# The norm of x between two blocks: sixteen VectorE operations or eight on GpSimd

## Chip, cores and metric

The kernel runs on one core of one Trainium2 chip. The metric is the device time of one execution in microseconds (us); the time of a kernel is the median of its runs.

## What is computed

Two transformer-like blocks follow one another on a stream `x` of 256 tokens by 2048 features. The first block (Hyena and SSD mixers, then an MLP) ends with an RMS norm, and what comes out is the stream of the second block, which begins with a norm of its own and an input projection:

```python
def first_block(...):
    ...
        x = x + g2 * sqrelu_mlp(hl2, w_mlp1[i], w_mlp2[i])
    return rmsnorm(x, final_norm_w)

def second_block(x, mem, norm_mix_g, w_in, ...):
    h = x
    for i in range(DEPTH):
        hn = rms_norm(h, norm_mix_g[i])
        proj = hn @ w_in[i]
        ...
        h = h + y @ w_out[i]
```

So the normed `x` is needed twice: inside the projection `hn @ w_in`, and much later as the stream to which `y @ w_out` is added. All is float32.

## The kernel before, in words

`x` lies in SBUF as `core.x`, 128 partitions by 16 feature tiles (KD = 16) by 256 tokens (T = 256).

**A linear stage** (`linear_stage`) multiplies a weight matrix by a tile of activations. An output tile is four quarters, each of four 128x128 weight blocks. For each quarter SyncE loads the weights into a ring, ScalarE rounds them to `core.hi` (`make_hi`, L204), VectorE subtracts to get `core.lo` (`make_lo`, L211), and TensorE multiplies both (`products`, L1098). There are four slots of hi and lo, so VectorE can be at most four quarters, one output tile, ahead of TensorE; when it falls behind by more than what lies ready, TensorE stands still. After a tile ScalarE copies half of the PSUM sum (L1000), VectorE adds the other half (L1063) and here also multiplies by a scale (L1068).

**The second input projection** is the stage `in2` in `second_block`: three layers of eight tiles, 24 tiles in all. Its weights are applied to the stream before the norm, and the norm comes in late: `LateNorms` finds two factors per token while the first tiles run. `in2_scale` is multiplied onto each output tile (L1068). `in2_first`, the inverse root of the first block's final norm, is found by a reciprocal after the third tile (L590, `inverse(dve, 1)`), which adds the second increment to the semaphore `late.scaled`. The middle layer has a sigmoid on ScalarE between L1068 and a copy on VectorE (L2954, L2955).

**Work beside the tiles.** A `Beside` object adds work of its own to the stage. `MixerSetup` prepares the second mixer's constants. On GpSimd (`issue`, L2074 to L2081) it issues one load, clears `s5.c`, waits, and issues 16 small loads from GpSimd's own DMA queue. On VectorE, `after_split` puts pieces of two generators (`vector_first`, `vector_second`) between the `make_lo` operations, by a count of columns; the second begins with quarter 48 of the stage, between whose `make_lo` and the next three stand two products of 512 elements (L2137), a sum (L2142) and then a reciprocal (L2144). On ScalarE, after the sigmoid of tile 10 (tiles counted from 0), three activations need two other tables (L2093 to L2096). `MixerInput`, which the diff touches, extends it: its `after_tile` runs on VectorE after each tile, and after tiles 4 to 19 multiplies one feature tile of `x` by its gain column (`final1`) and by `in2_first` in one operation (L2927). After the stage all engines meet at the end of the block; `x` is read again in the stage `mix2_out`, some 200 us later.

Each engine works in program order. GpSimd's program in this stage is `issue` alone. A `Chain` (`core.pool`, `core.dve`) makes the engine wait after an operation until it is complete.

Of the kernel before, what the change touches and what calls it, by code (L numbers as in the profile page):

```python
# [27 lines left out]
ALU = mybir.AluOpType  # L28
# [4 lines left out]
T = 256  # L33
TT = T // P
D = 2048
KD = D // P
# [51 lines left out]
def spread(ap, axis, n):  # L88

    v = ap.unsqueeze(axis)  # L90
    shape = list(v.shape)
    shape[axis] = n
    return v.broadcast_to(shape)
# [332 lines left out]
class Beside:  # L426
# [4 lines left out]
    def issue(self, pool):  # L431
        pass
# [16 lines left out]
    def after_tile(self, dve, n):  # L449
        pass  # L450
# [2463 lines left out]
class MixerInput(MixerSetup):  # L2914


    def __init__(self, core, s5, sb, late):
        super().__init__(core, s5, sb)
        self.late, self.first_rstd = late, late.first

    def after_tile(self, dve, n):
        if n == 2:
            self.late.inverse(dve, 1)
        if 4 <= n < 4 + KD:
            k = n - 4
            x = self.core.x[:, k, :]
            dve.scalar_tensor_tensor(x, x, self.core.prm["final1"][:, k:k + 1], self.first_rstd, ALU.mult, ALU.mult)  # L2927


def second_block(core, out, in2, in2_space):  # L2930
# [257 lines left out]
```

How the kernel before makes its waits and increments, by code:

```python
    def wait(self, eng, n):  # L102
        eng.wait_ge(self.sem, self.base + n)
# [8 lines left out]
    def step(self, eng, ins):  # L112
        ins.then_inc(self.sem, 1)
        self.n += 1
        eng.wait_ge(self.sem, self.n if self.i is None else self.i * self.per + self.n)
# [63 lines left out]
def stream(core, sp, w, count, next_w, first, base):  # L180
    rounds = count // RING
    if rounds > 1:
        with sp.Fori(0, rounds - 1) as i:
            for s in range(RING):
                sp.wait_ge(core.split, i * (2 * RING) + (base + 2 * s + 2))
                sp.dma_start(core.ring[:, s], core.block(w, i * RING + (first + RING + s))).then_inc(core.landed[s], 16)
    for s in range(RING):
        sp.wait_ge(core.split, base + 2 * (count - RING + s) + 2)
        if next_w is not None:
            sp.dma_start(core.ring[:, s], core.block(next_w[0], next_w[1] + s)).then_inc(core.landed[s], 16)
# [2 lines left out]
def make_hi(core, act, g, i, per, base):  # L197
    slot, at = g // 2 % RING, g % 2 * QUARTER
    if g % 2 == 0:
        act.wait_ge(core.landed[slot], i * (2 * per) + 16 * (base // 8 + g // 8 + 1))
    act.wait_ge(core.multiplied, i * per + (base + g + 1))
    act.activation(core.hi[:, g % SLOTS], core.ring[:, slot, at:at + QUARTER], ACT.Copy).then_inc(core.rounded, 1)
# [2 lines left out]
def make_lo(core, dve, g, i, per, base):  # L207
    slot, at = g // 2 % RING, g % 2 * QUARTER
    dve.wait_ge(core.rounded, i * per + (base + g + 1))
    dve.tensor_tensor(core.lo[:, g % SLOTS], core.ring[:, slot, at:at + QUARTER],
```

## Time and profile before

| what | us |
|---|---|
| median of 3 runs | 4068.04 |
| lowest and highest of them | 4067.47 and 4069.42 |
| the profiled execution, its own time | 4078.27 |
| its span, first to last instruction | 4076.4 |
| TensorE busy | 3808.1 |
| VectorE busy | 2763.2 |
| ScalarE busy | 2103.1 |
| GpSimd busy | 278.9 |
| stage `in2`, about | 1600 to 1756 |

The profile is of one execution. PE is TensorE, DVE VectorE, ACT ScalarE, POOL GpSimd and SP SyncE; L211 is line 211 of the kernel. In a timeline row stand the start, the time taken, the engine, the line, the operation and, in brackets, how long the engine had been idle before it and what released it. The time of one instruction runs from its start to its end, and holds what it waits once it has started. The page gives for the whole program which engine is busy; for this change the stretch from 1600 to 1756 us is read by itself.

### The profile page before, as it was taken

The page shows a single profiled execution, that of the slowest core. Times are in us where ns is not written, and L with a number is a line of the kernel's source. Part 1 is how long each engine was busy: PE and PEld are TensorE (multiplying, and loading weights), DVE is VectorE, ACT ScalarE, POOL GpSimd, SP SyncE. Part 2 cuts the span into 40 slices and gives each one's busy share as a digit, 9 for nine tenths or more (in the row PEclk, how much of TensorE's full clock was granted, in tenths as well). Part 3 has the DMA queues.
Part 4 walks back from the last instruction along what each step waited for, and adds up shares of the span by engine and source line. Part 5 has one row for each costly group of instructions (what it writes and reads, how often), then busy time and mean ns, then how long its engine had stood idle before and what let it go on. Part 6 is the DMA issues. An engine that isn't in the chain of part 4 may idle for free. (4 is left out here: it accounts for less than half of the span.)

```text
span 4076.4 us, 66074 instructions
## 1 busy us (share of the span) xinstructions
PE 3808.1 (93%) x22128; PEld 3146.1 (77%) x22128; DVE 2763.2 (68%) x5248; ACT 2103.1 (52%) x3953; POOL 278.9 (7%) x317
## 2 busy tenths in 40 slices
PE   7899997879999999996899998999879999999998
PEld 2466765768888888764788787888768888888887
DVE  3554346778886667896865575778786676666667
ACT  1443332556665556575454444555685555555554
POOL 4011100000000003041100000000000000000000
PEclk9999999989999999998999998999999999999999
DMA  9786770347776665531556454666417766666665
GB/s 346 284 297 238 258 251 0 93 149 210 210 211 197 190 186 181 168 114 56 179 173 183 144 165 142 212 215 207 150 50 221 224 205 188 190 187 189 189 185 162
DMA packets 204822, 753.82 MB, mean 185 GB/s; under 512 B 23859, under 2 KB 23892, under 8 KB 202708
## 3 DMA queue, kind: packets, MB, share of 16 engines
q1 hardware_dynamic: 176020, 647.07, 51.7%
q0 software_dynamic: 27168, 98.93, 6.8%
q10 hardware_dynamic: 1440, 5.24, 0.3%
q8 instruction: 120, 1.97, 0.2%
q14 instruction: 74, 0.61, 0.0%
HBM read 725.99 MB, written 25.17 MB: 184 GB/s over the span
## 5 line engine op out<-in xcount | busy, mean ns | idle before, releaser
L211 DVE TENSOR_TENSOR weights_lo<-ring,weights_hi 128x512 fp32r<-128x512 f32 x2240 | 1530.8, 697 | 978.8 <-ACT weights_hi L204 967.0
L204 ACT ACTIVATE weights_hi<-ring 128x512 fp32r<-128x512 f32 x2240 | 1398.3, 630 | 1396.4 <-PE ps L1098 1332.5
L1098 PE MATMUL ps<-expert_parts,weights_hi 128*128 128x512 f32 x4224 | 1460.0, 394 | 12.6 <-DVE expert_parts L1051 7.4
L1098 PE MATMUL ps<-expert_parts,weights_lo 128*128 128x256 f32 x4224 | 1141.5, 280 | 0.0
L1098 PEld LDWEIGHTS ps<-expert_parts,weights_hi 128*128 128x128 f32 x4224 | 779.1, 189 | 174.9 <-issue 14.9
L1098 PEld LDWEIGHTS ps<-expert_parts,weights_lo 128*128 128x128 f32 x4224 | 797.3, 189 | 21.4
L1098 PE MATMUL ps<-in_parts,weights_hi 128*128 128x512 f32 x1408 | 495.4, 398 | 27.2 <-PEq L836 15.9
L1098 PE MATMUL ps<-in_parts,weights_lo 128*128 128x256 f32 x1408 | 381.9, 281 | 0.0
L1098 PE MATMUL ps<-hidden,weights_hi 128*128 128x512 f32 x1024 | 351.5, 392 | 0.6 <-DVE weights_lo L211 0.6
L1098 PEld LDWEIGHTS ps<-in_parts,weights_hi 128*128 128x128 f32 x1408 | 261.9, 190 | 86.7 <-issue 26.9
L1098 PE MATMUL ps<-hidden,weights_lo 128*128 128x256 f32 x1024 | 276.0, 280 | 0.0
L1098 PE MATMUL ps<-h_parts,weights_hi 128*128 128x512 f32 x704 | 266.0, 406 | 8.1 <-PEq L703 8.1
L1098 PEld LDWEIGHTS ps<-in_parts,weights_lo 128*128 128x128 f32 x1408 | 267.2, 190 | 7.8
L1098 PEld LDWEIGHTS ps<-hidden,weights_hi 128*128 128x128 f32 x1024 | 187.8, 188 | 38.5 <-DVE weights_lo L211 0.9
L1098 PEld LDWEIGHTS ps<-hidden,weights_lo 128*128 128x128 f32 x1024 | 192.4, 188 | 5.4
L1098 PE MATMUL ps<-h_parts,weights_lo 128*128 128x256 f32 x704 | 193.2, 283 | 0.0
L1098 PEld LDWEIGHTS ps<-h_parts,weights_hi 128*128 128x128 f32 x704 | 133.6, 190 | 68.0 <-issue 41.3
L1098 PE MATMUL ps<-att_parts,weights_hi 128*128 128x512 f32 x512 | 176.1, 393 | 4.1 <-PEq L914 2.4
L389 PE MATMUL ps<-ada_ring,silu_c 128*32 128x512 f32 x688 | 115.3, 621 | 31.3 <-DMA ada_ring<-in_w_ada 31.3
L1098 PEld LDWEIGHTS ps<-h_parts,weights_lo 128*128 128x128 f32 x704 | 133.8, 190 | 8.9
L1098 PE MATMUL ps<-att_parts,weights_lo 128*128 128x256 f32 x512 | 138.0, 280 | 0.0
L1098 PEld LDWEIGHTS ps<-att_parts,weights_hi 128*128 128x128 f32 x512 | 94.0, 188 | 23.6 <-DVE weights_lo L211 2.7
(506 smaller groups left out, 4671.5 us busy)
## 6 DMA issues: line engine op xcount, KB each, us to landing
ring<-in_w_mlp SPq DMA_DIRECT2D x256, 512.0 KB, 3.7
ring<-in_w_u SPq DMA_DIRECT2D x256, 512.0 KB, 4.1
ring<-in_w_v_tab SPq DMA_DIRECT2D x256, 512.0 KB, 4.2
ada_ring<-in_w_ada POOLq DMA_DIRECT2D x124, 512.0 KB, 6.2
ring<-in_w_mix SPq DMA_DIRECT2D x88, 512.0 KB, 5.4
ring<-in_w_out SPq DMA_DIRECT2D x64, 512.0 KB, 3.6
ada_ring<-in_w_ada SPq DMA_DIRECT2D x48, 512.0 KB, 7.2
ring<-in_w_in SPq DMA_DIRECT2D x48, 512.0 KB, 4.0
```

Of the source, the lines that this page charges most:

```text
L204: act.activation(core.hi[:, g % SLOTS], core.ring[:, slot, at:at + QUARTER], ACT.Copy).then_inc(core.rounded, 1)
L211: dve.tensor_tensor(core.lo[:, g % SLOTS], core.ring[:, slot, at:at + QUARTER], core.hi[:, g % SLOTS].bitcast(F32), ALU.subtract).then_inc ...
L389: mm = pe.matmul(self.core.ps[32 * j:32 * j + 32, self.bank(part), :], self.cond[:, k, :], place[:, (j % 2) * BANK:(j % 2 + 1) * BANK], st ...
L1098: mm = pe.matmul(out, part[:, g % SLOTS, k, :], moving, start=at == 0 and part is core.hi, stop=last and part is core.hi)
```

## The change

VectorE's sixteen operations on `x` go. In their place GpSimd, once it has issued its loads, waits until `in2_first` is there, and then takes `x` four feature tiles at a time: it multiplies them in place by `in2_first` (the same 256 numbers for each of the four tiles) and then in place by the gains (one number for each feature tile, over its 256 tokens). That is four rounds of two operations, each of 128 partitions by 1024 elements, and each waits for the one before. `spread` makes a view with one axis of step 0.

```diff
@@ class MixerInput(MixerSetup)
         self.late, self.first_rstd = late, late.first
 
+    def issue(self, pool):
+        super().issue(pool)
+        core, late = self.core, self.late
+        pool.wait_ge(late.scaled.sem, late.scaled.base + 2)
+        for k in range(0, KD, 4):
+            x = core.x[:, k:k + 4, :]
+            core.pool.step(pool, pool.tensor_tensor(x, x, spread(self.first_rstd, 1, 4), ALU.mult))
+            core.pool.step(pool, pool.tensor_tensor(x, x, spread(core.prm["final1"][:, k:k + 4], 2, T), ALU.mult))
+
     def after_tile(self, dve, n):
         if n == 2:
             self.late.inverse(dve, 1)
-        if 4 <= n < 4 + KD:
-            k = n - 4
-            x = self.core.x[:, k, :]
-            dve.scalar_tensor_tensor(x, x, self.core.prm["final1"][:, k:k + 1], self.first_rstd, ALU.mult, ALU.mult)
```

## Rows read from the trace of the kernel before

**Rows 1.** The page: busy us, share of the span, instructions.

```profile
PE 3808.1 (93%) x22128; PEld 3146.1 (77%) x22128; DVE 2763.2 (68%) x5248; ACT 2103.1 (52%) x3953; POOL 278.9 (7%) x317
```

**Rows 2.** Windows: length, busy time by engine, TensorE's granted clock, DMA share, GB/s.

```profile
1630.00:1660.00 30.00, 30.00 (x174) 26.15 (x173) 23.71 (x43) 16.49 (x29) 4.53 (x7) 1.00 0.71 208
1660.00:1690.00 30.00, 24.61 (x123) 20.92 (x122) 21.42 (x37) 16.62 (x30) 1.60 (x3) 0.89 0.48 139
```

**Rows 3.** L2927 by source (ns min/median/max), then two neighbours of VectorE's timeline.

```profile
L2927 DVE SCALAR_TENSOR_TENSOR x<-x,params,in_first x16: 476/479/480, 1636.0 to 1733.6; 128x256 f32<-128x256 f32 x16
...
1684.67 0.48 DVE L2927 SCALAR_TENSOR_TENSOR x<-x,params,in_first 128x256 f32<-128x256 f32 x1
1685.07 2.48 DVE L211 TENSOR_TENSOR weights_lo<-ring,weights_hi 128x512 fp32r<-128x512 f32 x4
```

**Rows 4.** Timeline of TensorE, 1670 to 1730: all its rows with idle time.

```profile
1675.96 0.72 PE L1098 MATMUL ps<-in_parts,weights_hi 128*128 128x512 f32 x1 [2.85 <-DVE weights_lo L211]
...
1685.90 0.47 PE L1098 MATMUL ps<-in_parts,weights_hi 128*128 128x512 f32 x1 [2.54 <-DVE weights_lo L211]
...
1705.46 0.47 PE L1098 MATMUL ps<-in_parts,weights_hi 128*128 128x512 f32 x1 [0.96 <-DVE weights_lo L211]
1713.97 0.50 PE L1098 MATMUL ps<-in_parts,weights_hi 128*128 128x512 f32 x1 [1.22 <-DVE weights_lo L211]
1718.82 0.47 PE L1098 MATMUL ps<-in_parts,weights_hi 128*128 128x512 f32 x1 [0.35 <-DVE weights_lo L211]
1725.65 0.47 PE L1098 MATMUL ps<-in_parts,weights_hi 128*128 128x512 f32 x1 [0.98 <-DVE weights_lo L211]
```

**Rows 5.** Timelines, 1600 to 1780: three rows of GpSimd, one of VectorE.

```profile
1601.29 2.68 POOL L2075 MEMSET s_cc<- 128x3072 f32 x1
...
1666.91 0.63 POOL L2081 DMA_DIRECT2D s_cc<-in_s_c  x1 [3.62 <-issue]
...
1770.65 2.41 DVE L2375 TENSOR_TENSOR_SCAN mix_v<-s_r,mix_bt 128x256 f32<-128x256 f32 x4
...
1773.14 4.57 POOL L2231 TENSOR_TENSOR mix_os<-mix_v,mix_trig 128x2048 f32<-128x2048 f32 x1 [105.60 <-DVE mix_v L2375]
```

**Rows 6.** Timeline of GpSimd, first stage: a two-tensor sum, and a square.

```profile
54.36 1.27 POOL L767 TENSOR_TENSOR xbc<-xbc 128x512 f32<-128x512 f32 x1
...
69.78 1.89 POOL L763 TENSOR_TENSOR xbc<-xbc_ctx 128x1024 f32<-128x1024 f32 x1
```

**Rows 7.** Timelines: GpSimd and VectorE near 1943, near 50, and VectorE at 1775.

```profile
1942.35 7.01 POOL L881 TENSOR_TENSOR mem_squares<-mem 128x4096 f32<-128x4096 f32 x1 [84.73 <-DMA mem<-in_mem]
...
1943.05 6.87 DVE L211 TENSOR_TENSOR weights_lo<-ring,weights_hi 128x512 fp32r<-128x512 f32 x1 [0.63 <-ACT weights_hi L204]
...
49.99 2.05 DVE L1493 TENSOR_TENSOR filt_taps<-filt_taps 128x1024 f32<-128x1024 f32 x1
...
51.04 2.13 POOL L767 TENSOR_TENSOR xbc<-xbc 128x512 f32<-128x512 f32 x1
...
1775.16 2.29 DVE L2361 TENSOR_TENSOR ps<-ps,mix_trig 128x2048 f32<-128x2048 f32 x1
```

**Rows 8.** Timeline of VectorE, 1668 to 1680.

```profile
1668.20 0.69 DVE L211 TENSOR_TENSOR weights_lo<-ring,weights_hi 128x512 fp32r<-128x512 f32 x1 [0.66 <-ACT weights_hi L204]
...
1669.26 0.42 DVE L1068 TENSOR_TENSOR in_sums<-in_sums,in_scale 128x256 f32<-128x256 f32 x1
...
1675.12 0.69 DVE L211 TENSOR_TENSOR weights_lo<-ring,weights_hi 128x512 fp32r<-128x512 f32 x1 [4.27 <-ACT weights_hi L204]
...
1677.06 0.68 DVE L2137 TENSOR_TENSOR s_t<-s_rep 128x512 f32<-128x512 f32 x1
...
1679.72 3.35 DVE L2144 RECIPROCAL s_inv<-s_inv 128x512 f32<-128x512 f32 x1
```

**Rows 9.** Timeline of ScalarE, 1669 to 1677.

```profile
1669.72 0.42 ACT L2954 ACTIVATE in_sums<-in_sums 128x256 f32<-128x256 f32 x1 [1.28 <-DVE in_sums L1068]
...
1674.48 2.17 ACT L204 ACTIVATE weights_hi<-ring 128x512 fp32r<-128x512 f32 x4
```

## The prediction

> **What bounds the kernel now.** I began with the page's busy times: TensorE is busy 3808 of 4076 us and GpSimd 279 [rows 1], so work moved to GpSimd looks free. That is an average, and the change lives in one stage. The windows of that stage show two regimes [rows 2]: from 1630 to 1660 TensorE is busy all 30.00 us at granted clock 1.00, and nothing VectorE sheds there can be gained; from 1660 to 1690 it is busy 24.61 us, at 0.89 of its clock. So I read TensorE's waits [rows 4]. There are six between 1670 and 1730, all for `weights_lo` from VectorE (L211): 2.85 + 2.54 + 0.96 + 1.22 + 0.35 + 0.98 = 8.9 us. From 1675 to about 1726 VectorE, with the generator's work between its tiles, sets the pace; after that TensorE does again.
>
> **What is removed.** Sixteen operations on VectorE, 0.48 us each, overlapped with the next one so that the following L211 starts 0.40 us later [rows 3]. The first seven (tiles 4 to 10) and the last two lie where VectorE waits for others anyway: worth nothing, and no cover is needed once they are gone. Seven (tiles 11 to 17) lie in the stretch that VectorE paces: at most 7 x 0.40 = 2.8 us. But TensorE can take back only what it stood still for. One lies between the reciprocal and the wait that ends at 1685.90: 0.4. Then three come before 1705.46, and of 1.2 us only the 0.96 of that wait can be had. At 1713.97 VectorE is 1.6 us earlier in sum; that wait can shrink by all 0.64 more (total 1.60). At 1718.82 0.35 more (1.95), at 1725.65 0.45 more, as VectorE is by then 2.4 us earlier. Sum 2.4 + 0.4 = **-2.8 us**: all seven, in the end.
>
> **What is added: its length.** Eight GpSimd operations of 1024 elements with two SBUF operands. None of that size and kind is in the trace. A sum of 512 took 1.27 us [rows 6], a product of 2048 4.57 [rows 5]: (4.57 - 1.27) / 1536 is 2.15 ns an element, so 1024 take about 2.36 us (an estimate from these two). A square of 1024, one tensor read as both operands, took 1.89 [rows 6]; that is the lower end, because the repeated operands may be cheaper to read. Upwards I allow 3.0, since a view with step 0 in the innermost axis is nowhere in the trace. I take 2.36, because two different tensors are read. With 0.08 between two operations they are some 20 us in all.
>
> **What is added: when.** GpSimd's queue holds, in order, the load and the clearing of 1601, the sixteen small loads, then the new wait and the eight operations. The wait is for the reciprocal after tile 2, which the first L2927 at 1636.0 already used [rows 3], and nothing stands behind the operations until 1773. The last load is issued from 1666.91 to 1667.54, and an operation can start right behind an issue, as the clearing does at 1601.29 [rows 5]. So the eight start at about 1667.6, beside tiles 10 to 14. No DMA moves; SyncE's queue is untouched. The reader of `x` comes 200 us later.
>
> **What is added: whom it holds up.** This is the term that decides. An L211, 0.69 us else, took 6.87 us from 1943.05 to 1949.92; GpSimd's square of 4096 elements ran from 1942.35 to 1949.36 [rows 7]. So a VectorE operation that reads two tensors in SBUF waits until GpSimd's whole operation is over, then runs 0.56 us. It is mutual: at 49.99 VectorE took 2.05 us over 1024 elements, ending at 52.04, and the GpSimd sum begun at 51.04 took 2.13 in place of 1.27, the 1.00 it had to wait less what starting costs [rows 7]. They alternate, one for one. An operation that reads PSUM is spared: L2361, 2.29 us for 2048 elements, lay wholly inside a GpSimd product [rows 5, 7]. In `in2` L1063 is spared; L211, L1068 and the generator's products are not.
>
> **The walk.** GpSimd operations are G1 to G8, 2.36 us each, a VectorE operation let in between them 0.6 (0.4 for 256 elements). Starts and ends of before are [rows 8, 9].
> G1 runs to 1669.96; the L211 of 1668.20 ends at 1670.57 (TensorE has weights until 1673, no loss). G2 waits for it and ends at 1672.9; L1068 ends at 1673.3, before at 1669.68. ScalarE's sigmoid waits for L1068, and behind it in its queue are the two table loads and the sine, 4.76 us until the next four roundings begin: 1678.1 in place of 1674.48. G3 to 1675.7, G4 to 1678.1 and G5 to 1680.5 hit an idle VectorE. L211 of quarter 48, before at 1675.12, is released by ScalarE at 1678.7, waits for G5 and ends at 1681.1. G6 to 1683.5, product to 1684.1; G7 to 1686.5, second L211 to 1687.1; G8 to 1689.4, second product to 1690.0. Before, that product ended at 1677.74: VectorE is **12.3 us** late, and as it paced TensorE from here (the next wait of before is that of 1685.90, for what follows the reciprocal of 1679.72), TensorE is as late. Nothing gives it back: VectorE paces the stage to 1726, and TensorE is never idle from then on.
>
> **Sum.** 12.3 - 2.8 = +9.5 us. By 1.89 us an operation the same walk gives about +8.8 - 2.8 = +6; by 3.0 us each of the eight adds up to 0.64 more, about 5 us, less where VectorE idles: +14. The sum is made against the profiled execution, 4078.27 us with span 4076.4, which lies 10.2 us above the median of 4068.04; the terms do not depend on that, and I put the difference on the median: 4077.5.
>
> **Rivals.**
> *A, the lock costs less* (G operations near 1.9 us, or more of them falling in the 4.3 us in which VectorE idles before 1675.12): +4 to +8, 4072 to 4076. For it: G3 to G5 already fall there. Against: of the eight, five find VectorE with work.
> *B, not slower: GpSimd runs beside VectorE unhindered.* The place is the same eight operations, the price nothing, and what is left is the -2.8: 4065.2. It decides if operands repeated with step 0 leave VectorE its access, or if VectorE mostly reads PSUM, as in the next stage, where GpSimd's products cost it little. Against it stands the 6.87 us of a plain L211 [rows 7]. The Trainium skill, SBUF — State Buffer, section "SBUF: two separate sides", states that GpSimd and a VectorE operation with two SBUF inputs exclude each other for the whole instruction; the trace agrees, with the 6.87 us.
> *C, it starts later or holds longer.* If the first product starts at 1671 to 1673.5, fewer of the eight fall in VectorE's idle time. From 1671.0, two pass free, then six alternate with L211s, products and the sum: the fourth L211 ends at 1694.4 where before it ended at 1679.80, +14.6, less 2.8: +11.8, 4079.9. With GpSimd at 3 us, 4082. If TensorE's clock besides stays low (the first matmul behind the 2.85 us wait took 0.72 us, those behind short waits 0.47 [rows 4]), a few us more: up to 4087.
> *D, fetching code.* One more delay ahead of the first product would be that GpSimd has to fetch the routine for it, after sixteen loads and a clearing; from 1673.5 the same alternation over all of VectorE's backlog gives about +12, 4080. Against it: the product of 1773.14 started within 0.1 us of the end of the scan that released it (1770.65 + 2.41), though the clearing and the sixteen loads were the last that GpSimd had done [rows 5]. The Trainium skill, GPSIMD Engine Reference, section "Instruction dispatch", gives about 6 us for the first call of a freshly loaded routine; this row shows none.
> That the change doesn't do what it says I leave at nothing: after the last load there is nothing else GpSimd could do.
>
> **How the numbers follow.** Forecast (+8 to +11): 0.42. A: 0.27. B: 0.06. C: 0.20. D: 0.05. 0.2% of this kernel, about what a measurement can tell from no change, is 8.1 us. Faster by that much is beyond even all sixteen operations (16 x 0.48 = 7.7 us), so 0.02 for what I don't see. Slower: forecast, C and D, less what lies below 8.1: 0.63. Same: 0.35. The range leaves out B and the far end of C: 4070 to 4086.
>
> **What would show it.** L2927 gone; eight GpSimd rows from about 1667.6 to 1690, 2.3 to 2.4 us apart from waits; L211 and L2137 rows of 2 to 3 us in that stretch; L1068 of tile 10 about 2 us; a wait of TensorE of some 8 us in place of 2.85, with more waits of 3 to 4 us before 1700; the waits after 1715 nearly gone; the end of the stage about 9.5 us later, and everything after it only shifted. L211 at 0.69 us beside GpSimd would prove B. A start of GpSimd far from 1667.6, or products not near 2.36 us, would break the size, not the sign.

## The result and the profile after

| | us |
|---|---|
| median before, 6 runs | 4068.39 (4067.47 to 4069.42) |
| median after, 6 runs | 4082.65 (4080.64 to 4088.66) |
| ratio, with its 95% interval | 1.0032 (1.0021 to 1.0043) |
| same two kernels, measured again: 26 and 8 runs | 4071.93 and 4080.19; ratio 1.0024 (1.0014 to 1.0034) |
| the profiled execution after, and its span | 4081.43 and 4079.4 |

The change makes the kernel slower by 8 to 14 us, by the measurement one takes. Several runs of the kernel before in later measurements lay 5 us and more to either side of its median, so a difference of a few microseconds has to be read in the traces, stage by stage. The two profiled executions lie only 3.2 us apart, for one because the one before reached this stage 9.85 us later (1601.29 against 1591.44). I take a stage from its first clearing on GpSimd (L2075) to the next stage's first operation on VectorE (a clearing of `mix_c`, L2349).

The page after, busy times [rows 1 before]:

```profile
PE 3812.1 (93%) x22128; PEld 3147.7 (77%) x22128; DVE 2768.1 (68%) x5232; ACT 2103.5 (52%) x3953; POOL 295.7 (7%) x325
```

VectorE has sixteen instructions fewer and is 5 us busier: what was taken off it came back as time in which its other instructions stood. The windows of the whole stage `in2`, first before, then after. The columns are the length, then TensorE, weight loads, VectorE, ScalarE and GpSimd, TensorE's granted clock, DMA share and GB/s:

```profile
1601.29:1756.50 155.21, 142.26 (x778) 121.82 (x777) 118.09 (x207) 78.12 (x141) 13.80 (x17) 0.97 0.59 175
```

```profile
1591.44:1758.79 167.35, 147.28 (x778) 124.75 (x776) 125.35 (x191) 78.14 (x141) 32.14 (x26) 0.91 0.54 162
```

The stage takes 12.1 us more. TensorE's waits for `weights_lo` in it, from the view of waits (total, count, longest), before and after:

```profile
PE ps L1098 <- DVE weights_lo L211: 10.4, 7, 2.9
```

```profile
PE ps L1098 <- DVE weights_lo L211: 17.6, 9, 4.1
```

7.2 us more of waiting and 5.0 us more of being busy (147.28 against 142.26), with the granted clock at 0.91 in place of 0.97, are the 12.1, to rounding. The 5.0 are for the most part no cost of their own: they lie in a stretch in which TensorE waits for VectorE after every quarter. GpSimd's timeline after, from the last load on [rows 5] (L2927 and L2928 are its two new lines here):

```profile
1661.61 0.63 POOL L2081 DMA_DIRECT2D s_cc<-in_s_c  x1 [4.52 <-issue]
1662.25 2.38 POOL L2927 TENSOR_TENSOR x<-x,in_first 128x1024 f32<-128x1024 f32 x1
1664.71 1.89 POOL L2928 TENSOR_TENSOR x<-x,params 128x1024 f32<-128x1024 f32 x1
1666.68 2.70 POOL L2927 TENSOR_TENSOR x<-x,in_first 128x1024 f32<-128x1024 f32 x1
1669.46 2.22 POOL L2928 TENSOR_TENSOR x<-x,params 128x1024 f32<-128x1024 f32 x1
...
1679.62 2.22 POOL L2928 TENSOR_TENSOR x<-x,params 128x1024 f32<-128x1024 f32 x1
```

and VectorE's beside it [rows 8]:

```profile
1665.26 1.89 DVE L211 TENSOR_TENSOR weights_lo<-ring,weights_hi 128x512 fp32r<-128x512 f32 x1 [4.66 <-ACT weights_hi L204]
1667.07 2.86 DVE L2137 TENSOR_TENSOR s_t<-s_rep 128x512 f32<-128x512 f32 x1
1669.96 2.27 DVE L211 TENSOR_TENSOR weights_lo<-ring,weights_hi 128x512 fp32r<-128x512 f32 x1
1672.15 2.86 DVE L2137 TENSOR_TENSOR s_t<-s_rep 128x512 f32<-128x512 f32 x1
...
1680.12 2.27 DVE L211 TENSOR_TENSOR weights_lo<-ring,weights_hi 128x512 fp32r<-128x512 f32 x1
1682.31 3.34 DVE L2144 RECIPROCAL s_inv<-s_inv 128x512 f32<-128x512 f32 x1
```

The rows show the alternation: one GpSimd operation, one of VectorE, in turn, each waiting for the other. Alone a product takes GpSimd 2.38 us with `in_first` and 1.89 with the gain columns; the 2.70 and 2.22 hold the wait for one VectorE operation. Two products and two VectorE operations take 5.08 us (1669.96 to 1675.04), where VectorE alone went through three such operations in 1.94 us, 1675.12 to 1677.06 [rows 8]. The reciprocal starts 90.87 us after the stage's first clearing, before 78.43: 12.4 us late, all of it from those rows. Then 0.75 us are added at TensorE: behind the wait that follows the reciprocal its products take 0.63 us in place of 0.39 for 5.2 us (to 1693.6) (granted clock 0.50 from 1681.44 to 1691.44), in the kernel before for 3.7 us. About 1.0 is won back to the end.

Counted from that first clearing to the first operation of the norm at the end (L328) the program took 2478.6 us after and 2465.7 before; two further traces of before gave 2469.2 and 2469.3, two of after 2478.5 and 2475.7 (below). By the medians of the three each, 2478.5 and 2469.2, that is +9.3 us.

### The profile page after: what moved, and what is told of

It is laid out like the page before. It is cut to its first block and busy times, and to the rows that moved or that the text cites. A ratio compares the mean times of both kernels' runs of the same rounds, so it can differ in the third digit from the quotient of the medians.

```text
span 4079.4 us, 66067 instructions
## 1 busy us (share of the span) xinstructions
PE 3812.1 (93%) x22128; PEld 3147.7 (77%) x22128; DVE 2768.1 (68%) x5232; ACT 2103.5 (52%) x3953; POOL 295.7 (7%) x325
## 5 line engine op out<-in xcount | busy, mean ns | idle before, releaser
L211 DVE TENSOR_TENSOR weights_lo<-ring,weights_hi 128x512 fp32r<-128x512 f32 x2240 | 1537.8, 700 | 972.0 <-ACT weights_hi L204 960.6
L1098 PE MATMUL ps<-expert_parts,weights_hi 128*128 128x512 f32 x4224 | 1458.6, 394 | 12.3 <-DVE expert_parts L1051 7.1
```

The costliest lines, as they stand in the source:

```text
L211: dve.tensor_tensor(core.lo[:, g % SLOTS], core.ring[:, slot, at:at + QUARTER], core.hi[:, g % SLOTS].bitcast(F32), ALU.subtract).then_inc ...
L1098: mm = pe.matmul(out, part[:, g % SLOTS, k, :], moving, start=at == 0 and part is core.hi, stop=last and part is core.hi)
```

## Experiments

All lengths of the stage are from one trace of each kernel, since its median moves by several us for reasons ahead of the stage; the ratio of the medians stands beside them. The differences are against the 155.21 us of the first trace of before; two more traces of it, further down, lie within 0.14 us of that.

### Removal alone, addition alone

`no_norm`: the kernel before without its L2927.

```diff
-        if 4 <= n < 4 + KD:
-            k = n - 4
-            x = self.core.x[:, k, :]
-            dve.scalar_tensor_tensor(x, x, ...)
```

> Leaves out the norm's multiplication of x altogether: neither VectorE's sixteen operations nor GpSimd's eight. The gain of the removal by itself. By the prediction's step it is -2.8 us. By what the changed kernel's trace shows (in the sigmoid tiles L211 now waits 0.22 us for ScalarE's rounding, which comes after the sigmoid) it is only -1 to -1.5: some 0.1 a tile in tiles 11 to 15, 0.4 in tiles 16 to 18. If added work on GpSimd is what costs, this kernel is nowhere slower than before.

Stage 154.19 us: -1.0. Median 4067.3 against 4071.93, ratio 0.9990 (0.9982 to 0.9999). TensorE's waits for `weights_lo` come to 9.4 us in place of 10.4. Why not -2.8 is seen in two rows of the sigmoid tiles, VectorE's timeline after (`no_norm` has the same wait of 0.23 us there):

```profile
1687.05 0.29 DVE L2960 COPY proj<-in_sums 128x256 f32<-128x256 f32 x1 [0.48 <-ACT in_sums L2959]
1687.56 2.50 DVE L211 TENSOR_TENSOR weights_lo<-ring,weights_hi 128x512 fp32r<-128x512 f32 x4 [0.23 <-ACT weights_hi L204]
```

The next L211 needs a rounding that ScalarE begins only after the sigmoid. L2927 had filled 0.40 us between the copy and that L211; without it VectorE waits 0.23 us, and L211 starts only 0.10 us sooner behind the copy (0.51 against 0.61). VectorE looked fully busy there, but it was running level with ScalarE. Of the six waits of [rows 4] the last four became 0.81, 1.15, none and 0.58 us: 0.75 of the 1.0 us comes from the last two, by when the tiles have no sigmoid any more.

`added_only`: the changed kernel with VectorE's L2927 back, and GpSimd's eight products on an unused tile, behind one clearing of it.

```diff
+        core.pool.step(pool, pool.memset(self.scratch[:, 0:4, :], 1.0))
...
-            x = core.x[:, k:k + 4, :]
+            x = self.scratch[:, 0:4, :]
...
```

> Keeps VectorE's sixteen operations as before and adds GpSimd's eight operations, at the same place in its queue, but on the tile conv, which nothing uses in this stage (one clearing of 1024 elements, about 1 us, stands ahead of them). The cost of the addition by itself. If the eight operations hold VectorE up one for one, it is +13 to +15 us in the stage: the 12.4 us seen before the reciprocal, plus 0.4 to 1 for L2927's that must wait too, less nothing. If cost and gain simply add, added_only plus no_norm give the changed kernel within 1.5 us. If it were x itself (its place in memory, shared with the stage) that makes VectorE wait, this kernel costs nothing.

Stage 166.85 us: +11.6, a little under the expected 13 to 15; ratio 1.0033 (1.0021 to 1.0045). It is not `x` that VectorE waits for. Where L1068 and VectorE's product on `x` waited they took 2.15 and 2.18 us. With the removal's -1.0 that makes +10.6: within 1.5 us of the changed kernel's first trace (+12.1), as expected, but 3.2 above a later trace, `after_again` (+7.4), whose loads end as early as here, 61.2 us into the stage. Cost and gain don't simply add: the sixteen operations, when they stay, are held up too. The one after tile 9 alone took 2.18 us in place of 0.48, and the four L211 behind it 10.20 us, in `after_again` 8.55.

### Reading or only working

`clears`: in place of the products ten clearings of 2048 elements. The norm's multiplication is left out.

```diff
-        for k in range(0, KD, 4):
-            x = core.x[:, k:k + 4, :]
-            core.pool.step(pool, pool.tensor_tensor(x, x, spread(self.first_rstd, 1, 4), ALU.mult))
-            core.pool.step(pool, pool.tensor_tensor(x, x, spread(core.prm["final1"][:, k:k + 4], 2, T), ALU.mult))
+        for k in range(10):
+            core.pool.step(pool, pool.memset(self.scratch[:], 1.0))
```

> In place of the eight products GpSimd clears the tile conv ten times, 2048 elements each: some 18 to 19 us in a chain at the same place in its queue, so the same load on GpSimd, the same steps and the same writes to SBUF, but no reads. Leaves out the norm's multiplication of x. If what holds VectorE up is two engines reading SBUF, L211 stays at 0.69 us and the time is that of no_norm (-1 to -1.5 us). If it is any GpSimd instruction of that length, L211 takes 2 us and more again and the time is that of the changed kernel, +10 or more.

Stage 156.52 us: +1.3, where -1 to -1.5 was expected; ratio 0.9996 (0.9987 to 1.0005). Its timelines, GpSimd, then VectorE:

```profile
1649.07 18.64 POOL L2927 MEMSET conv<- 128x2048 f32 x10
```

```profile
1656.77 0.69 DVE L211 TENSOR_TENSOR weights_lo<-ring,weights_hi 128x512 fp32r<-128x512 f32 x1 [3.85 <-ACT weights_hi L204]
1657.38 0.69 DVE L2137 TENSOR_TENSOR s_t<-s_rep 128x512 f32<-128x512 f32 x1
...
1666.11 1.75 DVE L2959 COPY proj<-in_sums 128x256 f32<-128x256 f32 x1 [0.48 <-ACT in_sums L2958]
1667.78 2.48 DVE L211 TENSOR_TENSOR weights_lo<-ring,weights_hi 128x512 fp32r<-128x512 f32 x4
```

GpSimd is as busy as in the changed kernel (31.77 us in the stage against 32.14), in chained steps, and L211 takes its 0.69 us beside it. So GpSimd must read SBUF to hold up an operation with two SBUF operands. The expected -1 to -1.5 was missed by 2.3 us against `no_norm` for another reason: the copy of a sigmoid tile, one SBUF operand at 256 elements in 0.29 us, waited for the clearings twice and took 1.10 and 1.75 us. That agrees with the Trainium skill, SBUF — State Buffer, section "SBUF: two separate sides": VectorE operations in a two-port mode exclude any GpSimd operation, those with two SBUF inputs only a reading one. In which mode the copy runs the trace doesn't say; it waited, and L211 didn't.

What the two waits cost is read from the rows behind them. The first cost nothing: the reciprocal starts 78.5 us into the stage in both. The second made TensorE's next wait for L211 3.63 us in place of 2.48, and behind it TensorE's products took 0.63 us for 5.9 us in place of 3.7, so that it is busy 1.16 us longer in the stage (143.43 against 142.27).

### Where the eight stand

`between_loads`: one operation behind each of the last eight small loads. `n` counts the loads, and the wait for `late.scaled` stands ahead of the first one.

```diff
+    def after_load(self, pool, n):
...
+        k = 4 * ((n - 8) // 2)
+        x = core.x[:, k:k + 4, :]
+        by = spread(core.prm["final1"][:, k:k + 4], 2, T) if n % 2 else spread(self.first_rstd, 1, 4)
+        core.pool.step(pool, pool.tensor_tensor(x, x, by, ALU.mult))
```

> The changed kernel with the eight operations put one behind each of the last eight small loads, so that they run in the 2 to 5 us in which GpSimd otherwise waits to issue the next load, one in some 4 us, all in a stretch in which TensorE sets the pace and VectorE is busy some 20 of 30 us. If each operation only takes VectorE away for its own length, VectorE's four quarters of lead cover it: stage 154 to 157 us, as before or 1 us less. If each operation costs about the same wherever it stands (7.5 to 12.1 us by eight, 0.9 to 1.5 each), the stage takes 162 us or more again. The loads end no more than 2 us later.

Stage 162.24 us: +7.0; ratio 1.0032 (1.0021 to 1.0042). The lead covered only part of it. TensorE's timeline, three of its waits in a stretch where the kernel before has none:

```profile
1638.36 0.48 PE L1098 MATMUL ps<-in_parts,weights_hi 128*128 128x512 f32 x1 [1.25 <-DVE weights_lo L211]
...
1646.67 0.47 PE L1098 MATMUL ps<-in_parts,weights_hi 128*128 128x512 f32 x1 [1.98 <-DVE weights_lo L211]
...
1662.09 0.48 PE L1098 MATMUL ps<-in_parts,weights_hi 128*128 128x512 f32 x1 [2.41 <-DVE weights_lo L211]
```

`late_start`: one line more, a wait until tile 20's quarters are reached.

```diff
+        pool.wait_ge(core.split, self.quarters + 80)
```

> The changed kernel with GpSimd's eight operations held back until the quarters of tile 20 are being split, some 130 us into the stage, where TensorE sets the pace and the generator's work is over. Two operations and the two of VectorE let in between take 5.08 us in the changed kernel's trace, so eight take 20.3 us; in them VectorE does eight operations that read SBUF twice, for which it would need 9.0 us (five a tile of 5.61). It falls 11.3 us behind, has some 4.2 us of lead, and the removal gives 1 back: +5 to +8 us in the stage. If only VectorE's full stretch (tiles 11 to 17) made the operations costly, the stage takes 154 to 156 us.

Stage 164.29 us: +9.1, above the +5 to +8; ratio 1.0031 (1.0019 to 1.0043). The size was missed because VectorE was held up for longer than the 11.3 us expected: it is busy 127.26 us in the stage, against 112.89 in `no_norm` with the same instructions, so 14.4. In `between_loads` it is 127.46, so 14.6. Of these 10.1 and 8.05 us reached the stage's end (against 154.19 in `no_norm`). An idle third of VectorE's time was cover for part of them only: it stands idle in pieces of 0.65 us between the quarters, and an L211 that takes 2.5 us (four took 10.26 in `late_start`) is followed by the ones queued behind it.

`half`: GpSimd does tiles 0 to 7 of `x`, VectorE 8 to 15.

```diff
-        for k in range(0, KD, 4):
+        for k in range(0, KD // 2, 4):
...
+        if 4 + KD // 2 <= n < 4 + KD:
...
```

> GpSimd does tiles 0 to 7 of x in four operations, VectorE keeps tiles 8 to 15 beside output tiles 12 to 19, as before. If the operations held VectorE up independently it costs half: 3.8 to 6 us in the stage. If the first ones fall where VectorE has lead or waits for ScalarE, it costs less than half, 1 to 4 us, the more so when the loads end early (61 us into the stage rather than 70).

Stage 160.26 us: +5.05, about half, not less; ratio 1.0020 (1.0011 to 1.0030).

### Shorter operations

`single_tiles`: 32 operations of 256 elements for the same work. The two products behind these lines have the same factors, for one feature tile.

```diff
-        for k in range(0, KD, 4):
-            x = core.x[:, k:k + 4, :]
+        for k in range(KD):
+            x = core.x[:, k, :]
...
```

> GpSimd does the same products a tile at a time: 32 operations of 256 elements (0.7 us each, some 22 us in sum) in place of 8 of 1024. If what counts is the time for which GpSimd reads while VectorE wants to, VectorE is again held up for 12 us or more and the stage takes 161 us or more; since the two alternate, GpSimd's work stretches over 35 us and more, into VectorE's full stretch. If it is the length of a single wait that hurts, with VectorE's lead covering short ones, waits of 0.7 us cost nothing and the stage takes 154 to 157 us.

Stage 160.16 us: +4.95, between the two expectations; ratio 1.0012 (1.0003 to 1.0021). The windows of the stage:

```profile
1594.99:1755.15 160.16, 143.51 (x778) 122.50 (x776) 119.81 (x191) 77.82 (x141) 40.48 (x49) 0.96 0.56 169
```

VectorE is busy 119.81 us, against 112.89 in `no_norm` with the same instructions: held up 6.9 us, where the changed kernel's is held up 125.35 - 112.89 = 12.5 (11.5 and 11.7 in two further traces). The two still alternate, but GpSimd's work, which now stretches over 29 us, also falls into the reciprocal, the PSUM operations and the short gaps:

```profile
1674.48 0.94 POOL L2928 TENSOR_TENSOR x<-x,params 128x256 f32<-128x256 f32 x1
...
1679.97 0.61 POOL L2928 TENSOR_TENSOR x<-x,params 128x256 f32<-128x256 f32 x1
```

```profile
1674.87 1.10 DVE L2142 TENSOR_TENSOR s_inv<-s_t 128x512 f32<-128x512 f32 x1
1676.00 1.10 DVE L211 TENSOR_TENSOR weights_lo<-ring,weights_hi 128x512 fp32r<-128x512 f32 x1
1677.03 3.34 DVE L2144 RECIPROCAL s_inv<-s_inv 128x512 f32<-128x512 f32 x1
```

While both want SBUF an operation of VectorE takes 1.10 us in place of 0.69; during the reciprocal, which reads one operand, neither waits (3.34 and 0.61 us).

### The two kernels again, for the start and the next stage

> The changed kernel once more. In its first trace the stage in2 ended 12.1 us later than before, counted from the stage's start, and the whole rest of the program from that start on took 12.9 us more; the median rose by 14.3 us, with runs from 4080.6 to 4088.7. If the stage carries the cost, this trace shows 11 to 13 us in the stage again and +12 to +15 in the median. If what comes behind the stage (the next one took 2.4 us longer, with TensorE slower at its start) is a cost of its own that only some executions have, the next stage is at 0 to 1 us here and the runs again spread by several us.

> The kernel before once more, for one trace. It shows how far the stage in2 (155.2 us from its first clearing to the next stage's) and the next stage (103.5 us to its last product) come out the same in another execution. If the 2.4 to 3.0 us that the next stage took longer in all four kernels with work on GpSimd is theirs, it is 103 to 104 us here too; if it is a matter of how TensorE's clock happens to stand when the stage begins, it can be 106 here.

> The kernel before for a third trace, for the stage behind in2. So far that stage took 103.4 us twice in this kernel, 102.7 to 103.5 in three variants and 105.8 to 106.5 in five, always with TensorE's granted clock at 0.50 instead of 0.66 in its first 10 us. If that is the kernel's doing, it is 103.4 here again; if it is chance, 106 can come here too.

> The changed kernel for a third trace. VectorE's instructions take 11.5 to 14.5 us more in the stage than without the norm's multiplication (12.4 and 11.7 so far), whenever GpSimd starts. How much reaches the stage's end depends on where it starts: 167 us for the stage if the loads end 70 us into it, 162 to 163 if they end at 61. The next stage is at 105.8 to 106.5 if its clock is this kernel's doing, else at either value.

| trace | loads end, us into the stage | stage in2 | next stage |
|---|---|---|---|
| before, three traces | 65.6, 61.4, 61.4 | 155.2, 155.3, 155.4 | 103.5, 103.4, 103.5 |
| after | 70.2 | 167.35 | 105.8 |
| after_again | 61.2 | 162.67 | 106.3 |
| after_third | 61.2 | 162.41 | 103.4 |
| no_norm | 65.5 | 154.19 | 102.7 |
| added_only | 61.2 | 166.85 | 106.4 |

(The column of the loads is the start of the last of them, that of the next stage runs to its first closing product, L2381.) `after_again` missed what was expected of it: the stage cost 7.4 us, not 11 to 13, the median rose by 8.3, not 12 to 15, and the next stage was 2.9 us longer again, not 0 to 1. `after_third` came out at its expected 162 to 163: VectorE was busy 124.42 us, held up 11.5, as in `after_again` (124.59, 11.7). So in this kernel the length for which VectorE is held up hardly varies (11.5 to 12.5), but what reaches the end does (7.2 to 12.1). VectorE's timeline in `after_third`:

```profile
1658.73 2.20 DVE L1068 TENSOR_TENSOR in_sums<-in_sums,in_scale 128x256 f32<-128x256 f32 x1
...
1662.76 8.55 DVE L211 TENSOR_TENSOR weights_lo<-ring,weights_hi 128x512 fp32r<-128x512 f32 x4
...
1671.68 1.67 DVE L1068 TENSOR_TENSOR in_sums<-in_sums,in_scale 128x256 f32<-128x256 f32 x1
1673.82 1.87 DVE L2960 COPY proj<-in_sums 128x256 f32<-128x256 f32 x1 [0.48 <-ACT in_sums L2959]
1678.77 0.69 DVE L211 TENSOR_TENSOR weights_lo<-ring,weights_hi 128x512 fp32r<-128x512 f32 x1 [3.08 <-ACT weights_hi L204]
1683.37 3.35 DVE L2144 RECIPROCAL s_inv<-s_inv 128x512 f32<-128x512 f32 x1
```

Most of the eight fall on tiles 9 and 10, where VectorE has gaps of its own to give. L1068 of tile 10 ends 76.95 us into the stage, before at 68.39 [rows 8]: 8.6 us late, and ScalarE's table loads behind it as late. The last products fall into VectorE's wait for them and cost nothing; the reciprocal starts 8.5 us late. In the trace after, with loads to 70.2, only the first two fell into that wait and the other six on a VectorE that paced TensorE: all 12.4. The late start came once in three traces and was not set on purpose, so the link between start and cost is read from the rows. When the loads end varies in the kernel before as well, from 61.4 to 65.6.

The next stage is open. Its first ten us in windows, `after_again`, then `before_again`:

```profile
1750.31:1760.31 10.00, 6.93 (x64) 4.56 (x68) 9.93 (x8) 7.43 (x23) 0.00 (x0) 0.51 0.79 316
```

```profile
1744.14:1754.14 10.00, 6.15 (x81) 4.17 (x85) 9.93 (x8) 7.44 (x23) 0.00 (x0) 0.66 0.79 317
```

TensorE's granted clock over them is 0.51 or 0.66 of full speed; between the two levels of 1.2 and 2.4 GHz (0.5 and 1) that is the low one nearly throughout, or a change to the high one on the way. What it did before is the same in both: busy at a clock of 1.00 to the stage's end, then 2.50 us of waiting for the block. The low value came in six of nine kernels or traces with added GpSimd work (two of the three of after, and `added_only`, `clears`, `half` and `single_tiles`), and in none of the five without. The next stage took 105.8 to 106.4 us in those six and 102.6 to 103.5 in the other eight traces: some 2.4 to 3 us. `after_third` shows that it doesn't have to come with the change; whether the change makes it likelier isn't settled.

### A version to set against both

`two_a_tile`: VectorE does the work as before, but two tiles of `x` beside each of output tiles 4 to 9, 19 and 20.

```diff
-        if 4 <= n < 4 + KD:
-            k = n - 4
+        if 4 <= n < 10 or 19 <= n < 21:
+            for k in (2 * (n - 4), 2 * (n - 4) + 1) if n < 10 else (2 * (n - 19) + 12, 2 * (n - 19) + 13):
...
```

> No GpSimd: VectorE's sixteen operations of the kernel before, moved out of its full stretch: two each after output tiles 4 to 9, two each after 19 and 20, none after 10 to 18. If those in tiles 11 to 18 cost the 1.0 us that leaving them all out gave back (154.2 against 155.2), and two in one tile are covered where TensorE sets the pace, the stage takes 154.2 to 154.5 us: a gain of 0.7 to 1.0 us, too small to be told in the median. If a second operation a tile isn't covered, the stage takes 155 to 158.

Stage 154.18 us, the same as with the work left out: -1.0 to -1.2 against the three traces of before. Two operations a tile were free here, where TensorE sets the pace. The median, 4069.88 against 4070.63, ratio 0.9995 (0.9986 to 1.0004), can't show it.

## Why the prediction was right, step by step

The sign and the mechanism held. The size, +9.5 us, held more loosely: the first median rose by 14.3 us, above the forecast's own band of +8 to +11 and inside the range, the second by 8.3. In the traces the stage took 12.1 us more once, which is case C, and 7.4 and 7.2 twice, which is the size of case A; +9.3 for the rest of the program, by the medians of three traces, lies near the forecast partly because errors cancelled.

- **The lock, one for one**: right. Rows of 1.89 to 2.86 us for L211 and L2137, alternating, in the trace after; `clears` shows that it takes a GpSimd that reads, `added_only` that the tile doesn't matter. Rival B is out.
- **The length**: 2.36 us for each was right for the products with `in_first` (2.38) and too long for those with the gains (1.89, my lower end). The step-0 innermost axis made the operation cheaper, not dearer.
- **The start**: I put it at 66.3 us into the stage, on one trace; it was 70.8 in the trace after and about 61.8 in two others. Right behind the last issue, as assumed (1661.61 + 0.63, then 1662.25), and with no fetching of code: rival D is out. The scatter is that of the loads and was not to be had from one trace. The late start was case C, for which 11.8 us were forecast net; 12.1 came.
- **The walk**: 12.3 us at the second product; 12.4 were measured, with shorter products and a later start. The walk itself, with tile 10's L1068 and ScalarE's tables held up first, is not what that trace shows: there GpSimd began behind L1068. It is what the two early starts show, with 8.6 us at L1068 in place of my 3.6, the last products free, and the reciprocal 8.5 us late in place of 12.3. So the agreement of 12.3 and 12.4 is luck.
- **The removal** is the term that failed: "at most 7 x 0.40 = 2.8 us ... all seven, in the end". It is 1.0 us (`no_norm`). I read a full VectorE as an independent one. In the sigmoid tiles L211 also waits for ScalarE, and the gap left by L2927 shows as a wait of 0.23: 0.10 us a tile was to be had there, not 0.40.
- **"Nothing gives it back"**: within the stage right but for the 1.0 of the removal, and TensorE's low clock added 0.75 in the first trace, which my sum left out. But the next stage took 2.4 to 2.9 us more in two of three traces, which I had as unchanged.
- **What would show it**: a wait of some 8 us was not there; in the first trace it came as four, of 4.05, 2.09, 2.15 and 2.15, then 3.03; in `after_third` there was one of 6.53 us, where the walk was nearer to what I had drawn. Of the last three waits of [rows 4], 1.22, 0.35 and 0.98, there remained 1.15 and 0.58; I had them nearly gone.

## What to carry to other kernels

Before a tile operation goes to GpSimd, look not at GpSimd's load but at what VectorE does meanwhile: if its operations read two SBUF tensors, GpSimd's time is taken from VectorE's, and an engine with a third of its time idle in short pieces hides only part of waits of 2 us. If it must go there, short operations held VectorE up for less time than long ones (6.9 us against 11.5 to 12.5; the stage cost 4.95 against 7 to 12), and reading is most of what costs: clearings cost 2.3. An operation taken off an engine that looks full is worth its time only if the next one on that engine isn't waiting for another as well; leave it out once and measure, which here gives 1.0 us where I had 2.8.

## What the runs showed that I had not expected

- GpSimd's product with a view that repeats one number over 256 elements takes 1.89 us for 1024 elements, as long as its square of one tensor [rows 6]; with two tensors read in full it is 2.38.
- A GpSimd clearing holds up VectorE's copy of one SBUF tensor (1.10 and 1.75 us in place of 0.29) but not an operation with two (0.69).
- The same work in pieces of a quarter the size held VectorE up for 6.9 us in place of 11.5 to 12.5.
- TensorE's clock in the first 10 us of the next stage came in two kinds, 0.50 to 0.51 and 0.66, worth 2.4 to 3 us, behind the same 2.50 us wait.
